# Stage borders of a two-layer streaming encoder: normalisation products of the tile two back, one by one between the residual additions, with two buffers for 1/rms

**Profile.** How to read it: one execution, slowest core, us unless ns; L and a number is a source line. 1 busy time by engine, 2 the same in 40 slices (tenths; PEclk the granted TensorE clock), 3 DMA queues, 4 the chain that set the end, 5 groups by cost and what they waited for, 6 DMA issues and landing times.

```text
span 3293.5 us, 44903 instructions; the slowest of 8 cores (3273.7 to 3293.5 us)
## 1 busy us (share of the span) xinstructions
PE 2856.7 (87%) x15788; PEld 1517.0 (46%) x15788; DVE 1385.8 (42%) x2449; ACT 846.0 (26%) x1527; POOL 149.7 (5%) x259
## 2 busy tenths in 40 slices
PE   5999997966777776999998999996668957999996
PEld 2555553423343332555554555553334523555553
DVE  3323426856446555243235233325561036233325
ACT  3110122212544444210113110113713353110112
POOL 0000000000000000000000000000000000000000
PEclk9999999878898988999999999998979978999997
DMA  5232131611021020221220321221111000321212
GB/s 143 49 51 32 25 52 7 57 35 30 21 48 19 17 36 1 49 42 23 49 45 7 52 42 20 49 36 35 24 21 28 1 0 1 55 40 20 49 26 104
DMA packets 73686, 118.57 MB, mean 36 GB/s; under 512 B 27232, under 2 KB 45312, under 8 KB 73456
## 3 DMA queue, kind: packets, MB, share of 16 engines
q0 software_dynamic: 48976, 88.11, 18.0%
q1 hardware_dynamic: 24496, 27.58, 2.7%
HBM read 186.39 MB, written 17.34 MB: 62 GB/s over the span
## 4 chain that ended last, share of the span: by engine, by line
PE 77%; DVE 10%; issue 5%; ACT 5%; DMA 2%; SPq 1%; DVEq 0%; ACTq 0%; POOL 0%; POOLq 0%
PE pss L426 47%; PE ps L426 30%; DVE arena L1226 2%; DVE arena L1036 2%; SPq L1468 1%; DMA arena<-arena 1%; ACT arena L902 1%; DVE xT L1093 0%; ACT arena L876 0%; DMA poolA<-owa 0%; ACT arena L915 0%; ACT arena L917 0%; DVE arena L1219 0%; DVE arena L1279 0%; DMA yT<-arena 0%
## 5 line engine op out<-in xcount | busy, mean ns | idle before, releaser
L426 PE MATMUL pss<-arena,poolA 128*128 128x416 bf16 (+1 forms) x7840 | 1392.7, 340 | 42.7 <-ACT arena L929 32.1
L426 PEld LDWEIGHTS pss<-arena,poolA 128*128 128x128 bf16 x7840 | 769.5, 98 | 660.2 <-issue 59.5
L426 PE MATMUL ps<-arena,poolB 128*128 128x416 bf16 (+3 forms) x4328 | 812.6, 346 | 115.5 <-DVE xT L1063 51.0
L1074 DVE TENSOR_TENSOR arena<-pss,arena 128x416 bf16<-128x416 f32 (+1 forms) x440 | 258.6, 588 | 951.5 <-PE pss L426 951.5
L426 PEld LDWEIGHTS ps<-arena,poolB 128*128 128x128 bf16 (+1 forms) x4328 | 414.8, 100 | 500.5 <-issue 215.6
L812 ACT ACTIVATE arena<-pss 128x416 bf16<-128x416 f32 (+1 forms) x440 | 226.4, 515 | 1434.7 <-PE pss L426 1432.3
L1063 DVE SCALAR_TENSOR_TENSOR xT<-ps,xT 128x416 f32<-128x416 f32 (+1 forms) x640 | 374.4, 588 | 240.6 <-PE ps L426 240.2
L426 PE MATMUL ps<-arena 128*128 128x512 bf16 (+4 forms) x752 | 194.0, 342 | 80.0 <-DVE arena L1226 48.5
L426 PE MATMUL pss<-arena 128*128 128x416 bf16 (+4 forms) x1044 | 214.2, 340 | 9.9 <-ACT arena L969 9.9
L1226 DVE TENSOR_REDUCE arena<-ps 128x1 f32<-128x512 f32 (+2 forms) x320 | 186.5, 607 | 40.4 <-PE ps L426 35.6
L902 ACT ACTIVATE arena<-pss 128x1024 bf16<-128x1024 f32 (+1 forms) x168 | 145.0, 870 | 184.3 <-PE pss L426 182.8
(11 more groups left out here) (126 smaller groups left out, 1091.4 us busy)
## 6 DMA issues: line engine op xcount, KB each, us to landing
poolA<-wgu POOLq DMA_DIRECT2D x88, 512.0 KB, 5.7
poolB<-wd POOLq DMA_DIRECT2D x88, 256.0 KB, 10.9
xT<-xT_in SPq DMA_DIRECT2D x32, 208.0 KB, 10.6
yT<-arena SPq DMA_DIRECT2D x32, 208.0 KB, 2.1
poolA<-ewa POOLq DMA_DIRECT2D x10, 512.0 KB, 9.3
vv<-arena SPq DMA_DIRECT2D x32, 128.0 KB, 1.7
kT<-arena SPq DMA_DIRECT2D x16, 208.0 KB, 2.0
poolA<-owa POOLq DMA_DIRECT2D x6, 512.0 KB, 12.9
```

The lines of the kernel that those rows point to most:

```text
L426: return pe.matmul(out, lhsT=lhsT, rhs=rhs, start=start, stop=stop, skip_group_check=True)
L1074: dve.tensor_tensor(out=hT[gi % 2][:, fl, t0:t0 + m], in0=PS[2 + b][:, :m], in1=sg[b][:, :m], op=ALU.mult).then_inc(*sig("h", "h", i, f, t))
```

**Old kernel.**

| what | value |
| --- | --- |
| time, median of 3 runs | 3304.86 us (3294.24 to 3435.23) |
| the profiled execution's own time | 3295.07 us |
| span of its slowest core (core 1) | 3293.5 us |
| span of the eight cores | 3273.7 to 3293.5 us |
| TensorE busy | 2856.7 us, 87% of the span |
| VectorE busy | 1385.8 us, 42% |
| ScalarE busy | 846.0 us, 26% |
| GpSimd busy | 149.7 us, 5% |

**Reference program.**

```python
def rmsnorm(x, g):
    xf = x.astype(jnp.float32)
    y = xf * lax.rsqrt(jnp.mean(xf * xf, axis=-1, keepdims=True) + EPS)
    return y.astype(x.dtype) * g

def swiglu(h, wg, wu, wd):
    return (jax.nn.silu(h @ wg) * (h @ wu)) @ wd

for l in range(DEPTH):                       # DEPTH = 2
    x = x + 0.5 * swiglu(rmsnorm(x, ffn1_g[l]), ffn1_wg[l], ffn1_wu[l], ffn1_wd[l])
    h = rmsnorm(x, mix_g[l])
    y = even_mixer(h, ...) if l == 0 else odd_mixer(h, ...)
    x = x + y
    x = x + 0.5 * swiglu(rmsnorm(x, ffn2_g[l]), ffn2_wg[l], ffn2_wu[l], ffn2_wd[l])
return rmsnorm(x, final_g)
```

**Change tried.** The products of tile t - 2 now stand one by one between the additions of tile t: addition of chunk c of tile t, then product of chunk c of tile t - 2. The products of tiles 3 and 4 come behind the additions of tile 4, as before. 1/rms has two buffers, used in turn by even and odd tiles, so the logarithm of tile t waits for the last product of tile t - 2; the second buffer is the last 512 columns of the arena. The programs of TensorE, GpSimd and SyncE are untouched.

```diff
+        rstd2 = [rstd, arena[:, ARENA_W - 512:ARENA_W]]
...
                 act.wait_ge(*of("ss", k, t))
-                if t > 0:
-                    act.wait_ge(*of("xn", k, t - 1, DC - 1))
+                if t > 1:
+                    act.wait_ge(*of("xn", k, t - 2, DC - 1))
                 elif k > 0:
-                    act.wait_ge(*of("xn", k - 1, 4, DC - 1))
-                act.activation(out=rstd[:, :n], in_=PS[6][:, :n], func=AF.Ln, scale=1.0 / D, bias=EPS).then_inc(
-                    *sig("rstd", "ln", k, t))
+                    act.wait_ge(*of("xn", k - 1, 4 - t, DC - 1))
+                rs = rstd2[t % 2][:, :n]
+                act.activation(out=rs, in_=PS[6][:, :n], func=AF.Ln, scale=1.0 / D, bias=EPS).then_inc(*sig("rstd", "ln", k, t))
                 act.wait_ge(*of("ln", k, t))
-                act.activation(out=rstd[:, :n], in_=rstd[:, :n], func=AF.Exp, scale=-0.5).then_inc(*sig("rstd", "rstd", k, t))
+                act.activation(out=rs, in_=rs, func=AF.Exp, scale=-0.5).then_inc(*sig("rstd", "rstd", k, t))
...
-            def norm_tile(k, t, final=False):
+            def norm_part(k, t, c, final=False):
+
                 t0, n = TT[t]
...
+                if c == 0:
+                    dve.wait_ge(*of("rstd", k, t))
+                gs = pv[:, k * 8 + c:k * 8 + c + 1]
+                if not final:
+                    out = xn[:, c, t0:t0 + n]
+                else:
+                    out = yst[ny[0] % 4][:, :n]
+                    if ny[0] >= 4:
+                        dve.wait_ge(*of("y out", ny[0] - 4))
+                    ny[0] += 1
+                dve.scalar_tensor_tensor(out=out, in0=xT[:, c, t0:t0 + n], scalar=gs, in1=rstd2[t % 2][:, :n],
+                                         op0=ALU.mult, op1=ALU.mult).then_inc(*sig("xn", "xn", k, t, c))
+
+            def tail(k, part, final=False):
+
                 for t in range(5):
-                    tile_fn(t)
-                    if t >= 1:
-                        norm_tile(k, t - 1, final)
-                norm_tile(k, 4, final)
+                    for c in range(DC):
+                        part(c, t)
+                        if t >= 2:
+                            norm_part(k, t - 2, c, final)
+                for t in (3, 4):
+                    for c in range(DC):
+                        norm_part(k, t, c, final)
```

More of the change, by code:

```diff
@@ L1028, in prog_dve @@
             ny = [0]
-            def norm_tile(k, t, final=False):
+            def norm_part(k, t, c, final=False):
                 t0, n = TT[t]
[L1032 to L1046, removed]
-                for t in range(5):
-                    tile_fn(t)
-                    if t >= 1:
-                        norm_tile(k, t - 1, final)
-                norm_tile(k, 4, final)
+                if c == 0:
[11 more added lines that the diff above has]
+            def tail(k, part, final=False):
+                for t in range(5):
+                    for c in range(DC):
[5 more added lines that the diff above has]
+                        norm_part(k, t, c, final)
             def ffn(i):
@@ L1080, in ffn @@
                     else:
[L1081 to L1085, removed]
+                        tail([1, 3, 4, 6][i], lambda c, t, gi=gi: down(gi, c, t), i == 3)
             def project(name, k=None):
@@ L1100, in project @@
                 else:
[L1101 to L1105, removed]
+                    tail(k, one)
             def even_conv():
@@ L1361, in prog_dve @@
             for t in range(5):
-                norm_tile(0, t)
+                for c in range(DC):
+                    norm_part(0, t, c)
             ffn(0)
```

**Predicted.** It took VectorE's in-order queue, making TensorE wait at the borders, as what costs time. Gains of 73.4 + 17.0 + 13.2 + 1.2 = 104.8 us gave 3190 us on the profiled scale, median put at 3195, range 3183 to 3240.

**After the run.** Faster: a run takes 3.0% less time than it did.

The changed kernel takes **3196.6 and 3196.8 us** in the two executions that the comparison uses; its time against the kernel before is **0.9703 (95% interval 0.9684 to 0.9721)**, that is 3.0% faster. The median over all four, 3249.65 us, holds two executions in which the clock of one half of the chip was low, and is not compared. The profiled execution took 3196.79 us, 98.3 less than that of before. The predicted gain of 104.8 us and time of 3195 us were close, and the forecast mechanism is the one that came.

The account below looks back on a forecast made before the run.

Parts of the forecast that it names:

- an in-order queue: VectorE at the borders: additions that would free TensorE's banks stand behind products waiting for 1/rms; TensorE waited 51.0 and 46.6 us.
- Feed-forwards: Norms 1, 3, 4 and 6, sum 0 to sum 3: falls to TensorE's own pace, 29.2 us each, gaining 73.4 us.
- The pair: VectorE's one addition plus one product in the new order: 1.06 us, or 1.23 us if they do not overlap.
- Norm 5: Projection with groups of four matmuls: VectorE sets the pace, 28.8 us, gain 17.0 us; 4.6 at 1.2 GHz.
- Norm 2: Projection with groups of two matmuls: VectorE sets the pace, 26.6 us, gain 13.2 us; 7.9 at 1.2 GHz.
- I take the high clock: Projections: TensorE stays at 2.4 GHz, since groups of two with short pauses ran at clock 1.00 in one earlier stretch.
- The end: End of the kernel: the second buffer frees the last logarithm from waiting for products; gain 1.2 us, between 0 and 1.4.
- Two buffers inside a border: The logarithm's wait for products was not late inside a border, so the second buffer alone gives nothing there.
- Left at nothing: Output transfers, norm 4's wait for weights, and work behind tile 4's last group: no gain or loss counted.
- Lock-step: Rival: each bank returns only after a whole un-overlapped pair, 1.41 us a group; near 3249 us, chance 0.11.
- The low clock through all borders: Rival: TensorE, pausing in every group, stays at 1.2 GHz through all borders; slower, 3322 us, chance 0.05.
- That the projections gain nothing: Rival: with two banks the wait for 1/rms returns in every projection tile; 3220 us, chance 0.17.

Follow-up runs that it names:

- e1: The changed kernel with one buffer for 1/rms instead of two, new order kept: 3196.98 us, ratio 0.9706 to the kernel before.
- e2: The changed kernel with its two 1/rms buffers but the old order of products and additions: 3292.45 us, ratio 0.9994 to the kernel before.
- e5: The changed kernel with each product of tiles 0 to 2 at norms 1, 3 and 4 made twice: 3223.71 us in one execution.
- e6: The changed kernel with two filler matmuls into an unused bank behind each group of two at norm 2: 3194.64 us in one execution.
- e4: The changed kernel with the old order kept in the projections (norms 2 and 5): 3221.35 us, ratio 0.9776 to the kernel before.

**Why the prediction was right, point by point.**

- **What bounds the kernel: an in-order queue.** Right, and shown: the order alone gives the gain (e1), the buffers alone none that the time can tell (e2).
- **Feed-forwards, 29.2 us a border and 73.4 us in all.** Measured 29.22 four times and 73.3. Eight pairs, 8.5 us, fit into TensorE's 9.84 of a tile; e5's eight steps of 1.62 us, 12.98, do not, and VectorE paces the tile. Between the two nothing was tried.
- **The pair at 1.06 us.** Measured 1.06: 0.56 from product to addition and 0.50 from addition to product, which last 0.65 and 0.59 (rows of norm 1 above). The un-overlapped 1.23 us is not seen. It went with the sentence that the prediction takes from VectorE: DVE Perf Modes of the Trainium skill, section The DRAIN you can't avoid; the same section adds that a next operation that is not held (not made to wait for the earlier ones) starts earlier, which would fit these rows.
- **Norm 5, 28.8 us and a gain of 17.0.** Measured 28.83 and 17.0. With groups of four the clock held.
- **Norm 2, 26.6 us and a gain of 13.2.** The step that failed is "I take the high clock": 30.20 us and 9.6, between the two bounds of 13.2 and 7.9. The row that it was taken from the earlier trace rows has pauses too short to stand for this place, 0.18 us where the new order has 0.55. e6 gives the same border in 27.56 at clock 1.00. Its own fillers cost 1.0 of that (three times 0.35), so the missing 3.6 us is the clock. The sum itself is a little off too: its terms, 3 x 8.91 - 0.3, make 26.4 and not 26.6.
- **The end, 1.2 us.** Measured 0.65 on the slowest cores and 0.3 as the mean of eight, where the cores of one execution lie up to 1.1 us apart, so the size is hardly told from nothing. The buffer gives its 1.4 (e1 against the changed kernel); what the step left out is that the order alone costs 1.0 there. With the logarithm earlier the four output buffers are wanted sooner. The prediction had them back in time by the spacing of four pairs, but the products of tiles 3 and 4 stand in blocks without that spacing. They wait 1.87 us for transfers now, and 1.15 before, as the timelines of the slowest cores show, the changed kernel first and then the kernel before:

```profile
3184.50 0.65 DVE L1044 SCALAR_TENSOR_TENSOR arena<-xT,pv_sb,arena 128x416 f32<-128x416 f32 x1 [0.65 <-DMA yT<-arena]
3185.41 2.52 DVE L1044 SCALAR_TENSOR_TENSOR arena<-xT,pv_sb,arena 128x416 f32<-128x416 f32 x4 [0.25 <-DMA yT<-arena]
3188.39 2.34 DVE L1044 SCALAR_TENSOR_TENSOR arena<-xT,pv_sb,arena 128x400 f32<-128x400 f32 x4 [0.47 <-DMA yT<-arena]
3191.23 1.73 DVE L1044 SCALAR_TENSOR_TENSOR arena<-xT,pv_sb,arena 128x400 f32<-128x400 f32 x3 [0.50 <-DMA yT<-arena]
...
3282.04 1.22 DVE L1042 SCALAR_TENSOR_TENSOR arena<-xT,pv_sb,arena 128x416 f32<-128x416 f32 x2 [0.52 <-DMA yT<-arena]
3283.43 1.22 DVE L1042 SCALAR_TENSOR_TENSOR arena<-xT,pv_sb,arena 128x416 f32<-128x416 f32 x2 [0.17 <-DMA yT<-arena]
...
3288.77 2.40 DVE L1042 SCALAR_TENSOR_TENSOR arena<-xT,pv_sb,arena 128x400 f32<-128x400 f32 x4 [0.46 <-DMA yT<-arena]
```

- **Two buffers inside a border: nothing.** Right for the feed-forwards (e1); at norm 5 the buffer is worth 0.4 us.
- **Left at nothing: 2.2 us lost between the borders.** On the slowest cores the stretch ahead of norm 1 is 2.2 us shorter and that between norms 1 and 2 is 2.9 longer, but the latter varies by 11 us over the cores of either execution. The stretch between norms 3 and 4 is another matter: 442.66 us on all eight cores before, and 443.9 to 444.1 on seven of eight after. There the prediction's "behind the last group of tile 4 nothing changes" failed. Behind sum 4 of norm 3 the clock of these seven now falls, 199 matmuls in the 40 us from sum 3 where there were 206 or 207; on the eighth core it stays at 1.00, with 207 matmuls, and its stretch, 442.5 us, is no longer than before.
- **The sum** of 104.8 came to 98.3: 3.6 from norm 2, 0.55 from the end, 2.2 between the borders. Half of 9.8 us was added for the median of the runs shown, and by luck this hid most of that.
- **The rivals.** Lock-step did not come: it would have been 12.7 us a tile. The low clock through all borders did not come; it came at norm 2, in groups of two. The section A second HAM failure mode: psum-queue depth-cycling of TensorE: Matmul & The Clock Gate in the Trainium skill describes this; norm 2 bears it out, norm 5 and e5, with a pause in each group too, do not. That the projections gain nothing fell: they gained 26.5 us in their borders, and taking that back cost 24.6 of the time (e4).

**What to carry to other kernels.**

Where an engine serves two masters from one queue, put work that waits for a late result behind the work that frees the other engine's buffers: go back far enough for the wait to be over (here a tile, four fifths of the gain), then interleave one by one so that no block is longer than the buffers last. Before interleaving compare the pair's pace, from rows in which the two kinds follow one another, with what the other engine needs, for a group (here 1.06 against 1.055 us) and for a tile (8.5 against 9.84). And where groups between pauses get small, price that place at both clocks, since a border with twice the matmuls in each group was faster here.

**What the runs showed of the hardware.**

- The granted clock of two neighbouring cores stood at 0.81 for some 150 us without a break, while the other two of their die ran the same stretch at 1.00. That is between the two levels of 1.2 and 2.4 GHz, and no mixture of them over time, since every ten us read the same: 475 matmuls in place of 575 in 100 us. The sentence on the two levels ahead of the prediction does not hold for this stretch.
- The section Seeing it yourself of TensorE: Matmul & The Clock Gate in the Trainium skill names such a third level, 13/16, for the whole die once three of its cores run dense matmuls. The number agrees; the rest does not here, since only two cores of a die had it, and all eight ran dense feed-forwards at 1.00 for most of the kernel.
- In the borders with pauses of 0.41 us between groups of six matmuls (e5) and of 0.20 us between groups of four (norm 5) the clock stayed at 1.00; in the one with 0.55 us between groups of two it did not (norm 2). A row of norm 5 in the changed kernel:

```profile
2683.46 0.86 PE L427 MATMUL ps<-arena,poolB 128*128 128x416 bf16 x4 [0.20 <-DVE xT L1094]
```
